# Differential attention over a prompt: ScalarE's hi copy between the two exponentials of a step

## Chip, core and metric

The program runs on one core of a Trainium2 chip, in one launch. TensorE multiplies matrices, VectorE (DVE) and ScalarE (ACT) read the products from PSUM, GpSimd (POOL) works on SBUF alone, SyncE (SP) issues the DMAs. Each engine works through its own list of instructions in order and waits on semaphores. The metric is the time of one execution in microseconds; lower is better.

## The reference, cut to what matters

One step of a two-layer decoder trunk: a convolution layer, then a differential-attention layer, for a prompt of 1024 tokens and for 8 sampled sequences of 4 tokens. The change lies in the prompt's attention: 16 heads of 64 channels and two maps each, 4 heads per key and value group.

```python
def diff_attend(q, k, v, q_pos, k_pos, lam):
    s = jnp.einsum('ntkgch,nskch->nkgcts', q, k, preferred_element_type=jnp.float32) * SCALE
    mask = k_pos[None, :] <= q_pos[:, None]
    s = jnp.where(mask, s, -jnp.inf)
    p = jax.nn.softmax(s, axis=-1)
    a = p[:, :, :, 0] - lam * p[:, :, :, 1]
    return jnp.einsum('nkgts,nskv->ntkgv', a, v.astype(jnp.float32))
```

`c` runs over the two maps. Two softmaxes are taken over the same keys, the second is subtracted with the weight `lam`, and the difference multiplies the values. The tolerance is that of float32, so the kernel splits every operand of a product into a rounded part (hi) and the remainder (lo), and adds three products.

## The kernel before

The convolution layer, the projection of the attention and the rotation come first; then the prompt's attention (the block from line 1639), the samples' attention, the output projection and the last norm.

The attention runs over heads, and a head over 8 query tiles of 128 rows. A tile with up to 512 keys is one unit, a wider one two, so a head has 12 units and the stage 192. The program is a software pipeline of steps, one unit `y` each. Step numbers below count from 0 to 11 within a head. Widths in keys of the units of a head: 128, 256, 384, 512, then for the four wide tiles 512 and 128, 512 and 256, 512 and 384, 512 and 512.

What the engines do in step `y` (each has its own `step` function, and the order in it is the order on the engine):

- **TensorE**: `scores` of unit y for both maps (three products each, L1678, and the mask's product L1684 in a tile's last unit) into two PSUM banks; then `turn` of unit y-6 (`LAG` is 6): up to four 128x128 transposes of the combined weights (L1694) into bank 4 or 5; then, in some steps, `values` (L1712) and `total` (L1720).
- **VectorE**: `maxes`, the row maximum of each map from the scores' banks (L1855), and for a tile's second unit the smaller of both negated maxima (L1859); then `coefficients` of the tile that ended in the step before (L1867 to L1875); then `lo` of unit y-6: the turned group minus its hi part (L1888).
- **ScalarE**: `hi` of unit y-6: the turned group, rounded, from PSUM to SBUF (L1793); then `exp` of unit y for map 0 and for map 1 (L1777), each of which also sums its rows, and the two small `weight` exponentials after a tile's second unit (L1782); in some steps then a copy of queries or values, or `output`, which copies a finished result and squares it (L1800, L1802).
- **GpSimd**: `join`, which scales the two maps and adds them (L1928 to L1935), once per tile.

The scores alternate between two pairs of banks. `scores(y)` waits on `exp_done` for both exponentials of unit y-2, since they read the banks that it overwrites. `exp` waits for its row maximum (`mx_done`, or `run_done` for a tile's second unit). `hi` waits for `turn` (`tg_done`), `lo` for `hi` (`hi_done`), and `turn` of a group for the `lo` of the group two before it (`lo_done`). The first 15 steps and the last ones stand outside a loop over the groups, whose body is 48 steps.

Of the kernel before, what the change touches and what calls it, by code (L numbers as in the profile page):

```python
# [134 lines left out]
def build(nc, a, o):  # L135

    ctx = ExitStack()
    with ctx:
        def sem(name):

            return ctx.enter_context(nc.semaphore(name))
# [470 lines left out]
        class OutProj:  # L612
# [3 lines left out]
            y = [sem(f"y_done{s}") for s in range(2)]  # L616
# [975 lines left out]
        def due(y, top, steps):  # L1592

            return [(j, steps[y - UNITS * j]) for j in range(min(y, top - 1) // UNITS + 1) if y - UNITS * j in steps]

        def tile_of(y):

            j, r = divmod(y, UNITS)
            return (QT * j + r, 0) if r < 4 else (QT * j + 4 + (r - 4) // 2, r % 2)
# [5 lines left out]
        def tgroups(x):  # L1605

            j, i = divmod(x, QT)
            first = 12 * j + (i if i < 4 else 4 + 2 * (i - 4))
            return [(first + n, 4 * n, min(4, i + 1 - 4 * n)) for n in range(i // 4 + 1)]

        def parts(x):

            return 1 if x % QT < 4 else 2

        def unit_of(x, n):

            return tgroups(x)[n][0]

        def wides(x):

            return 4 * (x // QT) + max(0, x % QT - 4)

        def width(x, n):
            return min(512, P * (x % QT + 1) - 512 * n)

        def score_ap(x, n, c):
            return ps[:, 2 * (unit_of(x, n) % 2) + c, 0:width(x, n)]

        def stat(x, c0, n=1, step=1):
            return stats[:, x % NX, c0:c0 + (n - 1) * step + 1:step]  # L1630
# [8 lines left out]
        with nc.Block() as block:  # L1639
# [107 lines left out]
            def _(act):  # L1747
                def q_hi(g, j):
                    act.wait_ge(qraw_in[j % 2], 16 * (2 * g + j // 2 + 1))
                    if j >= 2:  # L1750
                        act.wait_ge(s_done, 2 * NU * g + 2 * UNITS * (j - 1))
                    act.activation(qhi[j % 2][:, :], qraw[j % 2][:, :], ACT.Copy).then_inc(qhi_ready, 1)

                def k_hi(g, part):
                    keys = slice(512 * part, 512 * part + 512)
                    act.wait_ge(kraw_in, 16 * (g + 1))
                    act.wait_ge(s_done, 2 * NU * g - 2 * (1 - part))
                    act.activation(khi[:, keys], kraw[:, keys], ACT.Copy).then_inc(kvhi_ready, 1)

                def v_hi(g):  # L1760
                    act.wait_ge(vraw_in, 16 * (g + 1))
                    act.wait_ge(pv_done, 2 * GH * g)
                    act.activation(vhi[:, :, :], vraw[:, :, :], ACT.Copy).then_inc(kvhi_ready, 1)

                def exp(g, x, n, c):
                    if n == 0:
                        act.wait_ge(mx_done, 2 * NU * g + 2 * unit_of(x, n) + c + 1)
                    else:
                        act.wait_ge(run_done, 4 * GH * g + wides(x) + 1)
                    if n == 0 and c == 0 and x >= QT:  # L1770
                        act.wait_ge(tg_done, NU * g + tgroups(x - QT)[-1][0] + 1)
                    if n == 0 and c == 1 and x >= 4:
                        act.wait_ge(comb_done, NX * g + x - 3)
                    dst = p0[x % QT] if c == 0 else p1[x % 4]
                    total = N_S + S_STEP * c if parts(x) == 1 else (N_SA, N_SB)[n] + 2 * c
                    peak = N_RUN + c if n else N_NM + 2 * c
                    act.activation(dst[:, 512 * n:512 * n + width(x, n)], score_ap(x, n, c), ACT.Exp,  # L1777
                                   bias=stat(x, peak), accum_out=stat(x, total)).then_inc(exp_done, 1)

                def weight(g, x):  # L1780
                    for c in range(2):
                        act.activation(stat(x, N_E + 2 * c), stat(x, N_NM + 2 * c), ACT.Exp, scale=-1.0,  # L1782
                                       bias=stat(x, N_RUN + c)).then_inc(weight_done, 1)

                def hi(g, y):
                    x, n = tile_of(y)
                    j, i = divmod(x, QT)
                    half = i // 4
                    tg, b0, nb = tgroups(x)[n]
                    if j >= 1 and i % 4 == 0 and n == 0:  # L1790
                        act.wait_ge(pv_done, 2 * (GH * g + j - 1) + half + 1)
                    act.wait_ge(tg_done, NU * g + tg + 1)
                    act.activation(aThi[half][:, b0:b0 + nb, (i % 4) * P:(i % 4 + 1) * P],  # L1793
                                   ps[:, 4 + tg % 2, 0:nb * P].rearrange("p (b n) -> p b n", b=nb),
                                   ACT.Copy).then_inc(hi_done, 1)

                def output(g, j, half):
                    act.wait_ge(pv_done, 2 * (GH * g + j) + half + 1)
                    act.wait_ge(n_done, 2 * (GH * g + j) + half)
                    act.activation(OG[:, bass.ds(GH * g + j, 1), 512 * half:512 * half + 512].rearrange(  # L1800
                        "p o n -> p (o n)"), ps[:, 6 + half, :], ACT.Copy)
                    act.activation(osq[:, :], ps[:, 6 + half, :], ACT.Square).then_inc(oev, 1)  # L1802

                def sums(g, j, half):
                    act.wait_ge(n_done, 2 * (GH * g + j) + half + 1)
                    act.activation(ssq[:, bass.ds(QT * (GH * g + j) + 4 * half, 4)], ps[:, 6 + half, 0:4], ACT.Copy
                                   ).then_inc(ssq_done, 1)

                def step(g, y, top):
                    j = y // UNITS  # L1810
                    if y in (NU - 1, NU) and top > NU:
                        k_hi(g + 1, y - NU + 1)
                    if 0 <= y - LAG < top:
                        hi(g, y - LAG)
                    if y < top:
                        x, n = tile_of(y)
                        for c in range(2):
                            exp(g, x, n, c)
                        if n == 1:
                            weight(g, x)  # L1820
                    if y % NU == NEW_VALUES and y < top:
                        v_hi(g + y // NU)
                    if y % UNITS == NEXT_Q and UNITS * (j + 1) < top:
                        q_hi(g, j + 1)
                    for h, half in due(y, top, OUTPUTS):
                        output(g, h, half)
                    for h, half in due(y, top, SUMS):
                        sums(g, h, half)
# [3 lines left out]
                for y in range(PRE):  # L1832
                    step(0, y, NU)
                with act.Fori(0, NG - 1) as g:
                    for y in range(PRE, NU + PRE):
                        step(g, y, 2 * NU)
                for y in range(PRE, NU + TAIL):
                    step(NG - 1, y, NU)
# [606 lines left out]
```

## Time and profile before

| | us |
|---|---|
| median of 3 runs | 2266.55 (2259.95 to 2269.52) |
| the profiled execution | 2265.3 |
| its span, first to last instruction | 2263.5 |
| the prompt's attention in it | about 1365 to 1843 |

A busy share is the part of a stretch in which an engine executed instructions. In the timelines, a row gives the start in microseconds from the start of the span, the length, the engine, the line, the instruction, what it writes and reads with shapes, and how often it repeats in the row; in brackets stands the engine's idle time before it and what ended that. Neighbouring instructions of ScalarE overlap a little, so the distance between two starts is smaller than the length. `ps` is PSUM, `p` the exponentials, `aThi` and `aTlo` the turned weights' two parts, `stats` the row statistics. The clock is TensorE's granted clock, 1.00 for 2.4 GHz and 0.50 for 1.2 GHz.

### The profile page before, as it was taken

How to read it: one execution, taken by the hardware profiler on the slowest of the kernel's cores; microseconds unless marked ns; L12 is line 12 of the kernel's file. 1: busy time of each engine (PE TensorE's matmuls, PEld its weight loads, DVE VectorE, ACT ScalarE, POOL GpSimd, SP SyncE). 2: the span in 40 equal slices, each digit the busy share in tenths (PEclk: the TensorE clock that was granted, in tenths of full speed). 3: DMA queues.
4: the chain of work that ended last, by engine and by line, in shares of the span. 5: the costliest groups of instructions: out<-in, count | busy, mean ns of one | idle time of the engine just before them, and what ended most of it. 6: DMA issues, size and time to landing. Idle time of an engine off the chain costs nothing. (4 is left out here: it accounts for less than half of the span.)

```text
span 2263.5 us, 36790 instructions
## 1 busy us (share of the span) xinstructions
PE 2064.8 (91%) x12977; PEld 1896.3 (84%) x12977; DVE 1162.0 (51%) x2104; ACT 1003.6 (44%) x2070; POOL 1305.0 (58%) x879
## 2 busy tenths in 40 slices
PE   5999999999968998999999997888888878988998
PEld 4999999999968998999999995666666666758998
DVE  4799999999485003222100007767677754436001
ACT  5565656555443112111221117878777862324111
POOL 3699999999485224444312228877877851225332
PEclk8999999999889998999999997979898988998998
DMA  7111112112233223333432331010000027852221
GB/s 258 44 59 58 54 57 66 57 49 75 85 134 114 66 65 117 106 106 102 130 103 80 99 122 57 20 39 10 31 26 19 1 66 242 257 191 66 78 72 77
DMA packets 183364, 195.73 MB, mean 86 GB/s; under 512 B 12074, under 2 KB 147699, under 8 KB 182611
## 3 DMA queue, kind: packets, MB, share of 16 engines
q1 hardware_dynamic: 183232, 194.12, 27.5%
q8 instruction: 65, 1.06, 0.2%
q14 instruction: 67, 0.55, 0.1%
HBM read 145.46 MB, written 47.63 MB: 85 GB/s over the span
## 5 line engine op out<-in xcount | busy, mean ns | idle before, releaser
L258 PE MATMUL ps<-Hhi,w_hi 128*128 128x352 f32 x2064 | 670.0, 325 | 8.1 <-POOL w_lo L238 8.0
L258 PE MATMUL ps<-Hlo,w_hi 128*128 128x352 f32 x2064 | 663.9, 322 | 0.0
L258 PE MATMUL ps<-Hhi,w_lo 128*128 128x352 f32 x2064 | 663.7, 322 | 0.0
L238 POOL TENSOR_TENSOR w_lo<-w_raw,w_hi 128x1024 fp32r<-128x1024 f32 x116 | 290.3, 2504 | 583.9 <-ACT w_hi L234 583.8
L234 ACT ACTIVATE w_hi<-w_raw 128x1024 fp32r<-128x1024 f32 x116 | 122.5, 1057 | 650.3 <-PE ps L258 401.6
L258 PEld LDWEIGHTS ps<-Hhi,w_hi 128*128 128x128 f32 x2064 | 389.1, 189 | 10.9 <-issue 10.6
L258 PEld LDWEIGHTS ps<-Hlo,w_hi 128*128 128x128 f32 x2064 | 389.8, 189 | 0.0
L258 PEld LDWEIGHTS ps<-Hhi,w_lo 128*128 128x128 f32 x2064 | 388.7, 188 | 0.0
L997 POOL TENSOR_TENSOR pool_acc<-pool_acc,prod 128x512 f32<-128x512 f32 x224 | 321.5, 1435 | 28.5 <-POOL pool_acc L997 1.4
L1777 ACT ACTIVATE p<-ps,stats 128x512 f32<-128x512 f32 (+3 forms) x384 | 220.4, 585 | 37.7 <-DVE stats L1859 18.9
L1855 DVE TENSOR_REDUCE stats<-ps 128x1 f32<-128x512 f32 (+3 forms) x384 | 195.4, 550 | 75.3 <-PE ps L1684 47.4
L909 ACT ACTIVATE prod<-u_pairs,dw_pair_sums 128x512 f32<-128x512 f32 x240 | 162.1, 716 | 123.4 <-POOL pool_acc L997 80.0
L1935 POOL TENSOR_TENSOR p<-p,p 128x128 f32<-128x128 f32 (+7 forms) x128 | 182.5, 1426 | 10.7
L1077 DVE SCALAR_TENSOR_TENSOR ps<-U,dww,ps 128x512 f32<-128x512 f32 (+1 forms) x240 | 178.5, 744 | 0.0
L627 PE MATMUL ps<-Ghi,w_hi 128*128 128x352 f32 x672 | 149.4, 331 | 30.8 <-DVE Glo L736 14.0
L701 DVE TENSOR_TENSOR Y<-ps,xres 128x1056 f32 x16 | 20.1, 1258 | 291.2 <-PE ps L627 291.0
L1087 DVE SCALAR_TENSOR_TENSOR ps<-U,dww,ps 128x512 f32<-128x512 f32 x224 | 167.1, 746 | 1.1
L1678 PE MATMUL ps<-khi,qhi 64*128 64x512 f32 (+3 forms) x384 | 92.8, 479 | 66.3 <-ACT p L1777 52.6
L627 PE MATMUL ps<-Glo,w_hi 128*128 128x352 f32 x672 | 147.3, 328 | 0.0
L627 PE MATMUL ps<-Ghi,w_lo 128*128 128x352 f32 x672 | 146.7, 326 | 0.0
L627 PEld LDWEIGHTS ps<-Ghi,w_hi 128*128 128x128 f32 x672 | 116.8, 193 | 34.0 <-issue 17.3
L1339 DVE TENSOR_TENSOR klo<-kraw,khi 128x512 fp32r<-128x512 f32 x8 | 6.2, 790 | 245.0 <-ACT khi L1334 235.9
(270 smaller groups left out, 3617.1 us busy)
## 6 DMA issues: line engine op xcount, KB each, us to landing
w_raw<-conv_w_in SPq DMA_DIRECT2D x48, 512.0 KB, 3.7
w_raw<-attn_w_in SPq DMA_DIRECT2D x40, 512.0 KB, 4.7
kpage<-cache_k SPq DMA_DIRECT2D x64, 256.0 KB, 2.9
vpage<-cache_v SPq DMA_DIRECT2D x64, 256.0 KB
res<-Y SPq DMA_DIRECT2D x2, 4224.0 KB, 17.7
gate<-sg SPq DMA_DIRECT2D x16, 528.0 KB, 5.1
sgl<-gate SPq DMA_DIRECT2D x16, 528.0 KB, 3.6
xres<-res SPq DMA_DIRECT2D x16, 528.0 KB, 3.7
```

The source lines that it names most:

```text
L234: act.activation(whi[s][:, :, :], raw[s][:, :, :], ACT.Copy).then_inc(w_hi, 1)
L238: pool.tensor_tensor(wlo[s][:, :, :], raw[s][:, :, :], whi[s][:, :, :].bitcast(F32), ALU.subtract).then_inc(w_lo, 1)
L258: mm = pe.matmul(ps[:, 3 * dst + c, 0:CH], w[:, k, :], r(k)[:, c * CH:(c + 1) * CH], start=start and k == 0 and w is whi[s] and r is rhs_h ...
L627: mm = pe.matmul(ps[:, 3 * d + c, 0:CH], w[:, kk % KD, :], r[:, kk, c * CH:(c + 1) * CH], start=(kk == 0 and w is wh and r is Ghi), stop=( ...
L909: act.activation(prod[r % 4][:, :], us[j % 2][:, q:q + HALF], ACT.Copy, scale=dws[:, j, q:q + 1]).then_inc(prod_ready, 1)
L997: pool.tensor_tensor(pacc[j % 2][:, :], pacc[j % 2][:, :], prod[r % 4][:, :], ALU.add).then_inc(prod_used, 1)
L1077: dve.scalar_tensor_tensor(out=acc[0][:, 0:n], in0=uk, scalar=wk, in1=acc[0][:, 0:n], op0=ALU.mult, op1=ALU.add).then_inc(a_tap, 1)
L1087: dve.scalar_tensor_tensor(out=acc[1], in0=uk, scalar=wk, in1=acc[1], op0=ALU.mult, op1=ALU.add).then_inc(b_tap, 1)
L1678: mm = pe.matmul(dst[c], ql[s][rows_, i * P:(i + 1) * P], kr[rows_, 512 * n:512 * n + w], start=m == 0, stop=m == 2 and not masked)
L1777: act.activation(dst[:, 512 * n:512 * n + width(x, n)], score_ap(x, n, c), ACT.Exp, bias=stat(x, peak), accum_out=stat(x, total)).then_inc ...
L1855: dve.tensor_reduce(stat(x, N_NM + 2 * c + n), score_ap(x, n, c), AX.X, ALU.max, negate=True).then_inc(mx_done, 1)
L1935: pool.tensor_tensor(a[:, 0:w], a[:, 0:w], b[:, 0:w], ALU.add).then_inc(comb_done, 1)
```

## The change

In `step` of ScalarE, `hi` of unit y-6 stood ahead of both exponentials of unit y. It now stands between them: map 0's exponential, `hi`, map 1's exponential. No instruction is added or taken away, and no wait: the same instructions stand in another order on ScalarE, and each keeps the wait that it had. The lists of the other engines stay as they are.

```diff
@@ step, on ScalarE
                     if y in (NU - 1, NU) and top > NU:
                         k_hi(g + 1, y - NU + 1)
+                    if y < top:
+                        x, n = tile_of(y)
+                        exp(g, x, n, 0)
                     if 0 <= y - LAG < top:
                         hi(g, y - LAG)
                     if y < top:
-                        x, n = tile_of(y)
-                        for c in range(2):
-                            exp(g, x, n, c)
+                        exp(g, x, n, 1)
                         if n == 1:
                             weight(g, x)
```

ScalarE before, at the start of the loop's body, steps 3 and 4 of a head (`p_3_8866` and `p_4_8867` take map 0, `p_3_8862` map 1):

```order
L1793 ACTIVATE aThi_8852<-ps 128x3x128
L1767 ISA
L1771 REGISTER_ALU
L1777 ACTIVATE p_3_8866,stats<-ps,stats 128x512
L1767 REGISTER_ALU
L1773 ISA
L1777 ACTIVATE p_3_8862,stats<-ps,stats 128x512
L1792 REGISTER_ALU
L1793 ACTIVATE aThi_8852<-ps 128x4x128
L1767 REGISTER_ALU
L1771 REGISTER_ALU
L1777 ACTIVATE p_4_8867,stats<-ps,stats 128x512
```

ScalarE of the change at the same place:

```order
L1771 ISA
L1777 ACTIVATE p_3_8866,stats<-ps,stats 128x512
L1792 REGISTER_ALU
L1793 ACTIVATE aThi_8852<-ps 128x3x128
L1767 REGISTER_ALU
L1773 ISA
L1777 ACTIVATE p_3_8862,stats<-ps,stats 128x512
L1767 REGISTER_ALU
L1771 REGISTER_ALU
L1777 ACTIVATE p_4_8867,stats<-ps,stats 128x512
L1792 REGISTER_ALU
L1793 ACTIVATE aThi_8852<-ps 128x4x128
```

In each step map 0's exponential has moved ahead of the hi copy; map 1's still comes after it.

ScalarE from the end of step 10 through step 11 (`p_7_8870` is map 0, `p_3_8862` map 1), with what the change takes out and puts in:

```order
 L1802 ACTIVATE osq<-ps 128x512
+L1769 REGISTER_ALU
+L1777 ACTIVATE p_7_8870,stats<-ps,stats 128x512
 L1792 REGISTER_ALU
 L1793 ACTIVATE aThi_8852<-ps 128x128
-L1769 REGISTER_ALU
-L1777 ACTIVATE p_7_8870,stats<-ps,stats 128x512
-L1777 ACTIVATE p_3_8862,stats<-ps,stats 128x512
-L1782 ACTIVATE stats<-stats 128x1 x2
-L1792 REGISTER_ALU
-L1793 ACTIVATE aThi_8852<-ps 128x4x128
+L1777 ACTIVATE p_3_8862,stats<-ps,stats 128x512
```

The hi copy of one block that followed the square of the output now follows map 0's exponential.

VectorE, the same before and after, from `lo` of step 3 through the maxima and `coefficients` to `lo` of step 4:

```order
L1888 TENSOR_TENSOR aTlo_8854<-ps,aThi_8852 128x3x128
L1854 REGISTER_ALU
L1855 TENSOR_REDUCE stats<-ps 128x1
L1854 REGISTER_ALU
L1855 TENSOR_REDUCE stats<-ps 128x1
L1871 TENSOR_REDUCE stats<-stats 128x1
L1872 RECIPROCAL stats<-stats 128x1
L1886 REGISTER_ALU
L1888 TENSOR_TENSOR aTlo_8854<-ps,aThi_8852 128x4x128
```

Nothing has moved here: the `lo` of a step stands ahead of the maxima of the next.

## Rows read from the trace of the kernel before

**Rows 1.** Attention stage: us, busy PE, PEld, DVE, ACT, POOL, clock, DMA.

```profile
1365.00:1843.00 478.00, 411.15 (x2735) 303.62 (x2734) 345.68 (x1097) 378.39 (x1194) 389.38 (x399) 0.88 0.07 23
```

**Rows 2.** Waits, 1380 to 1830: total us, times, longest.

```profile
PEld ps L1678 <- ACT p L1777: 69.9, 85, 2.5
...
ACT aThi L1793 <- PE ps L1694: 60.2, 60, 2.8
...
DVE aTlo L1888 <- ACT aThi L1793: 25.5, 31, 1.4
```

**Rows 3.** Timeline, ScalarE, steps 1 to 6: start, us, instruction, idle before.

```profile
1698.92 0.47 ACT L1777 ACTIVATE p<-ps,stats 128x256 f32<-128x256 f32 x1 [0.53 <-DVE stats L1855]
...
1701.26 0.59 ACT L1777 ACTIVATE p<-ps,stats 128x384 f32<-128x384 f32 x1
...
1703.31 0.68 ACT L1777 ACTIVATE p<-ps,stats 128x512 f32<-128x512 f32 x1
...
1703.97 0.69 ACT L1777 ACTIVATE p<-ps,stats 128x512 f32<-128x512 f32 x1
...
1705.18 0.68 ACT L1777 ACTIVATE p<-ps,stats 128x512 f32<-128x512 f32 x1
...
1705.84 0.69 ACT L1777 ACTIVATE p<-ps,stats 128x512 f32<-128x512 f32 x1
...
1707.46 0.62 ACT L1793 ACTIVATE aThi<-ps 128x512 fp32r<-128x512 f32 x1
1707.94 0.41 ACT L1777 ACTIVATE p<-ps,stats 128x128 f32<-128x128 f32 x1
...
1709.44 0.69 ACT L1777 ACTIVATE p<-ps,stats 128x512 f32<-128x512 f32 x1
```

**Rows 4.** Timeline, VectorE, steps 2 to 6.

```profile
1701.41 0.69 DVE L1888 TENSOR_TENSOR aTlo<-ps,aThi 128x512 fp32r<-128x512 f32 x1 [0.16 <-ACT aThi L1793]
1702.53 1.29 DVE L1855 TENSOR_REDUCE stats<-ps 128x1 f32<-128x512 f32 x2 [0.43 <-PE ps L1684]
...
1703.87 0.54 DVE L1888 TENSOR_TENSOR aTlo<-ps,aThi 128x384 fp32r<-128x384 f32 x1
1704.32 1.28 DVE L1855 TENSOR_REDUCE stats<-ps 128x1 f32<-128x512 f32 x2
...
1708.12 0.69 DVE L1888 TENSOR_TENSOR aTlo<-ps,aThi 128x512 fp32r<-128x512 f32 x1 [1.21 <-ACT aThi L1793]
1708.72 1.28 DVE L1855 TENSOR_REDUCE stats<-ps 128x1 f32<-128x512 f32 x2
```

**Rows 5.** Timeline, TensorE: the scores of steps 5 and 6.

```profile
1704.80 0.33 PE L1678 MATMUL ps<-khi,qhi 64*128 64x128 f32 x2 [0.15 <-ACT p L1777]
...
1706.67 0.50 PE L1678 MATMUL ps<-khi,qhi 64*128 64x512 f32 x2 [0.66 <-ACT p L1777]
```

**Rows 6.** Timeline, ScalarE, steps 9 to 11.

```profile
1690.35 0.58 ACT L1777 ACTIVATE p<-ps,stats 128x384 f32<-128x384 f32 x1 [0.15 <-DVE stats L1859]
...
1692.99 0.69 ACT L1777 ACTIVATE p<-ps,stats 128x512 f32<-128x512 f32 x1
...
1695.11 0.69 ACT L1777 ACTIVATE p<-ps,stats 128x512 f32<-128x512 f32 x1 [0.20 <-DVE stats L1859]
...
1695.79 0.68 ACT L1777 ACTIVATE p<-ps,stats 128x512 f32<-128x512 f32 x1
```

**Rows 7.** Timeline, VectorE, steps 10 and 11.

```profile
1691.13 1.29 DVE L1855 TENSOR_REDUCE stats<-ps 128x1 f32<-128x512 f32 x2 [0.18 <-PE ps L1678]
...
1693.60 1.28 DVE L1855 TENSOR_REDUCE stats<-ps 128x1 f32<-128x512 f32 x2
```

**Rows 8.** Timeline, TensorE: the scores of the next head's step 1.

```profile
1696.61 0.39 PE L1678 MATMUL ps<-khi,qhi 64*128 64x256 f32 x2 [1.58 <-ACT p L1777]
```

**Rows 9.** Two heads, one per stretch, columns as in Rows 1.

```profile
1540.52:1571.74 31.22, 27.71 (x178) 21.05 (x177) 21.54 (x70) 23.69 (x76) 24.44 (x26) 0.84 0.05 17
...
1667.53:1694.60 27.07, 23.56 (x178) 17.50 (x177) 21.52 (x70) 23.48 (x76) 24.42 (x26) 1.00 0.06 20
```

## The prediction, made before the changed kernel ran

> **What bounds the kernel now.** I read the busy times by stretch first: the change acts in the prompt's attention alone, 478 us of the span. There TensorE is busy 411 us, GpSimd 389, ScalarE 378 and VectorE 346 at a mean clock of 0.88 [rows 1]. No engine is full, so waits between engines set the pace. In the table of waits, TensorE's scores wait 69.9 us in 85 places for an exponential (at the weight load, which comes first), ScalarE's hi copy waits 60.2 us in 60 places for the transposes, and VectorE's `lo` waits 25.5 us in 31 places for the hi copy [rows 2]. The first is the wait that can lengthen the stage. The second is what the change fills. The third tells who suffers when the copy comes later.
>
> Then I read the timelines of a head in which the clock stays at 1.00. TensorE waits for an exponential in two places. Place A: the scores of steps 5 and 6 start at 1704.80 and 1706.67, each after a wait for `p` [rows 5], right after the second exponentials of steps 3 and 4, which start at 1703.97 and 1705.84 [rows 3]. Place B: the scores of the next head's step 1 start at 1696.61 after 1.58 us of waiting [rows 8], 0.82 after step 11's second exponential began at 1695.79 [rows 6]. Between the places the timeline shows TensorE going from one product to the next, so there a later exponential costs nothing.
>
> **What the change can give.** The scores of a unit need both exponentials of the unit two before. The coefficients need both row sums. Nobody waits for map 0's exponential alone, so its earlier start is worth something only if map 1's then ends earlier too. That happens only where ScalarE stood waiting for late transposes while a maximum was ready.
>
> **What it moves, step by step.** Instructions, durations, DMAs and their queues stay; GpSimd and SyncE issue what they did. Moved is the hi copy, behind one exponential and behind the wait for that exponential's maximum; queued behind the same wait are map 1's exponential and whatever the step adds. VectorE's list has `lo` ahead of the next step's maxima. So a chain closes that ran beside the exponentials until now: exponential 0, hi copy, `lo`, next maximum, next exponential 0.
>
> Its pieces for 512 columns: from an exponential to the next instruction 0.66 (1703.31 to 1703.97) [rows 3]; from the hi copy's start at 1707.46 [rows 3] to `lo` at 1708.12 0.66 [rows 4]; from there to the maximum at 1708.72 0.60 [rows 4]; from there to the exponential at 1709.44 0.72 [rows 3]. The sum is 2.64 a step. Without the exponential it was 1.98, against a mean step of 27.07 / 12 = 2.26 in this kind of head [rows 9]. The chain was under the mean step and now is over it; the bracket "1.21 <-ACT aThi" at 1708.12 [rows 4] shows that the old one already ended a wait of VectorE once.
>
> Place A. Step 1's exponential waits 0.53 for its maximum [rows 3]; a copy of about 0.3 ran in that time and now comes after. So step 2's exponential starts at 1701.26 - 0.48 (four blocks, 1707.46 to 1707.94) + 0.3 = 1701.08 [rows 3], and its 384 columns hold ScalarE 0.56 (0.59 long, less the overlap). Copy 1701.64, `lo` 1702.30 (was 1701.41), maximum of step 3 1702.90 (was 1702.53) [rows 4], exponential 1703.62 (was 1703.31) [rows 3], copy of three blocks (0.38) 1704.28, second exponential 1704.66 (was 1703.97): 0.7 late, and so are the scores of step 5. `lo` of step 3 comes at 1704.83 (was 1703.87), the maximum of step 4 at 1705.28 (was 1704.32) [rows 4], its exponential at 1706.00 (was 1705.18), the copy at 1706.66, the second exponential at 1707.14 (was 1705.84) [rows 3]. The scores of step 6 are 1.3 late, and TensorE has nothing else to do meanwhile.
>
> Place B, in the old place's times. Step 9's exponential stays at 1690.35 [rows 6]; copy 1690.91, `lo` 1691.57, maximum of step 10 1692.17 (was 1691.13) [rows 7], exponential 1692.89, copy 1693.55, second exponential 1694.03 (was 1692.99) [rows 6]; `lo` 1694.21, maxima of step 11 1694.81 (was 1693.60) [rows 7]. Step 11 needs both maxima and the smaller of them, 1.51 after the first begins (1693.60 [rows 7] to 1695.11 [rows 6]): exponential 1696.32, one-block copy, second exponential 1697.16 (was 1695.79): 1.37 late, and so is the next head's step 1.
>
> Together 2.7 a head at full clock. The delays of `lo` reach nobody else: a transpose needs the `lo` of two steps earlier, which still ends a microsecond before, and the values take it later still. GpSimd's joins get their coefficients as much later as the steps move, and with 389 of 478 us busy [rows 1] it has room. If that cover were gone, a step would lose up to the 0.9 by which `lo` of step 2 moved.
>
> Where the clock reads 0.50 at a head's start, TensorE is behind and steps 1 and 2 have time to spare; the chain then begins at step 3. With its exponential unmoved, step 4's comes 0.66 + 0.55 + 0.45 + 0.72 = 2.38 after it (0.55 and 0.45 for three blocks, the latter from 1703.87 to 1704.32 [rows 4]), against 1.87 before (1703.31 to 1705.18) [rows 3], and the copy adds 0.48: at most 1.0, of which I take 0.8. Such a head loses 0.8 + 1.3 = 2.1. Of 15 stretches, one a head from the second on, with the two in rows 9 as samples, nine read a mean clock below 0.9 and six 0.97 or 1.00. Six heads at 2.7, less place B of the last head, which no head follows, are 14.8; nine at 2.1 are 18.9; the first, whose copies begin in step 6, counts 1: 35 us.
>
> The clock is the open cost. The nine heads have a fall at their start, the six have none. A head with one takes 31.22 at a mean clock of 0.84, one without 27.07 at 1.00 [rows 9]: 4.1, less the 0.6 by which the change costs less there, 3.5. In the rows the falls come after TensorE's waits at the head's boundary, which is where place B adds waiting. Bounds: none of the six other entries falls, 0; all six, 21; below zero if a shifted wait spares one, which I don't exclude but have no row for. I take three of six, 10. Sum 35 + 10 = 45 on the profiled execution's 2265.3: 2310. The median of the three runs is 1.3 higher, which is within what I can't tell.
>
> How long an exponential holds ScalarE is a term of the chain: 0.66 in the rows, its row sum read out included [rows 3]. The Trainium skill (ScalarE: Activation LUTs, What ACT_TABLE_LOAD costs) gives 280 ns and 0.833 ns a column with a pointer bias, and 93 ns of overlap between neighbours: an estimate of 0.61. By it the six exponentials of the two places would cost 0.05 less each and the whole 5 us less; the row decides.
>
> **Rivals.**
> *The gap is filled (faster).* ScalarE waits 60.2 us in 60 places for transposes [rows 2]; an exponential run there would let the second one end earlier, by the length of a four-block copy, 0.48, at best: 60 x 0.48 = 29. With a third lost to maxima that aren't ready, 20, so 2245. It decides if the maximum is mostly ready before the transposes. For it: the waits are there. Against it: a maximum is ready 0.72 after it begins, and in place A the first exponential already follows the copy at once. The Trainium skill (Perfetto Trace Analysis, Optimization Strategy) advises to find an engine's gaps and make what they wait for start sooner or finish faster; by that rule this result would follow.
> *No change.* ScalarE's copy comes late but VectorE has enough idle time, 132 of 478 us [rows 1], and TensorE's other work covers the rest: 2265, at most 11 off. Against it: two waits for `p` in a row in place A.
> *Half the chain.* Part of the delay is absorbed and no clock falls: two thirds of 35, 2265 + 23 = 2288.
> *The clock falls everywhere.* All six entries, and four falls inside heads, where place A adds idle time: 35 + 21 + 14 = 70, 2335.
> That the change does nothing is excluded: ScalarE's list shows the other order.
>
> **How the numbers follow.** Forecast 0.62 (own range 2297 to 2325), half the chain 0.17 (2277 to 2297), clock everywhere 0.12 (2325 to 2345), no change 0.05, filled gap 0.04. The range 2284 to 2336 leaves out the two last, about a third of half the chain and half of the clock case, some 0.2. Half a percent is 11 us, about what a measurement of this kernel can tell from no change. Faster 0.04, same 0.05, slower 0.91.
>
> **What would show it.** Right: the copy's wait for transposes falls from 60 to under 20 us; VectorE's `lo` waits for the copy in over 100 places instead of 31, over 70 us in all; the scores' wait for `p` grows by 25 us or more; the stage takes about 520 us; a head at full clock takes 29 to 30. Wrong step by step: if `lo` doesn't wait more, the chain isn't there; if it waits and heads at full clock stay at 27, TensorE's work covers it; if these heads lengthen and the sum is off, the clock is, which the count of heads below 1.00 tells. Wrong altogether: the second exponentials of steps 3, 4 and 11 end no later against their scores than before.

## The result, and the profile after

| | before | with the change |
|---|---|---|
| median | 2267.34 us (2259.95 to 2269.52, 4 runs) | 2322.59 us (2318.27 to 2332.01, 4 runs) |
| the profiled execution's span | 2263.5 | 2330.2 |
| the prompt's attention in it | 478 | 547.5 |

The ratio is 1.0255, with a 95% interval of 1.0216 to 1.0295: slower by 55 us. The profiled execution of the changed kernel is the slowest of its four, so sizes are compared by medians, and the profile is read for what waits where.

Stretches of the changed kernel follow, columns as in [rows 1]: the attention, then a head (1596.55 to 1629.50) with the highest clock of all, then the two halves of a usual one.

```profile
1363.90:1911.40 547.50, 446.28 (x2732) 329.42 (x2731) 353.85 (x1097) 378.33 (x1195) 388.45 (x399) 0.81 0.06 21
...
1596.55:1629.50 32.95, 25.68 (x180) 18.89 (x178) 22.65 (x71) 24.28 (x77) 26.40 (x28) 0.95 0.05 16
...
1701.00:1718.00 17.00, 13.28 (x84) 10.40 (x83) 10.38 (x35) 11.70 (x37) 15.29 (x16) 0.80 0.10 31
1718.00:1734.70 16.70, 14.81 (x97) 10.50 (x94) 11.52 (x35) 11.87 (x40) 8.99 (x11) 0.90 0.00 0
```

The attention takes 69.5 us more and the rest of the span 2.8 less, so the whole loss lies in the attention. ScalarE and GpSimd are as busy as before, to a microsecond [rows 1]. The clock went from 0.88 to 0.81, and no head is left at 1.00 in this execution. In the head from 1701.0 to 1734.7 the clock falls in both halves; in the kernel before, that head ran at 1.00 [rows 9].

The waits of the changed kernel from 1380 to 1880 (total, times, longest), which answer to [rows 2]:

```profile
ACT p L1777 <- DVE stats L1856: 110.8, 100, 3.4
PEld ps L1678 <- ACT p L1777: 104.9, 107, 2.5
DVE aTlo L1889 <- ACT aThi L1793: 95.0, 114, 1.3
...
PEld ps L1694 <- DVE aTlo L1889: 5.0, 3, 1.7
```

Two lines of the kernel before for the first and the last of them, from 1380 to 1830:

```profile
ACT p L1777 <- DVE stats L1855: 14.4, 19, 2.1
...
PEld ps L1694 <- DVE aTlo L1888: 7.3, 15, 1.0
```

And what ended ScalarE's idle time ahead of the hi copy, over the whole stage:

```profile
its engine sat idle before it (us, times) until:
  PE ps L1694: 5.0, 3
```

The wait that the change fills has all but gone: 5.0 us in the whole stage, where it was 60.2 in the middle of it alone. In its place `lo` waits for the copy 114 times in place of 31 (the line numbers after the edit are one higher), the exponentials wait for their maximum 100 times in place of 19, and the scores wait 35 us longer for exponentials. The transposes, which wait for `lo` too, wait no longer than before: 5.0 us against 7.3.

Place A and place B of the changed kernel in the head around 1600. The clock is 1.00 through both, and 0.50 for 3.4 us between them, from the scores at 1598.86 that end place B. ScalarE first (place B is at the top):

```profile
1591.26 0.58 ACT L1777 ACTIVATE p<-ps,stats 128x384 f32<-128x384 f32 x1 [1.22 <-DVE stats L1860]
...
1591.83 0.59 ACT L1793 ACTIVATE aThi<-ps 128x512 fp32r<-128x512 f32 x1
...
1593.78 0.69 ACT L1777 ACTIVATE p<-ps,stats 128x512 f32<-128x512 f32 x1 [0.43 <-DVE stats L1856]
...
1594.46 0.59 ACT L1793 ACTIVATE aThi<-ps 128x512 fp32r<-128x512 f32 x1
...
1597.19 0.69 ACT L1777 ACTIVATE p<-ps,stats 128x512 f32<-128x512 f32 x1 [0.50 <-DVE stats L1860]
...
1598.02 0.69 ACT L1777 ACTIVATE p<-ps,stats 128x512 f32<-128x512 f32 x1
...
1606.90 0.69 ACT L1777 ACTIVATE p<-ps,stats 128x512 f32<-128x512 f32 x1 [0.79 <-DVE stats L1856]
...
1609.28 0.69 ACT L1777 ACTIVATE p<-ps,stats 128x512 f32<-128x512 f32 x1 [0.55 <-DVE stats L1856]
...
1610.44 0.69 ACT L1777 ACTIVATE p<-ps,stats 128x512 f32<-128x512 f32 x1
```

VectorE of the changed kernel at the same times:

```profile
1592.46 0.69 DVE L1889 TENSOR_TENSOR aTlo<-ps,aThi 128x512 fp32r<-128x512 f32 x1 [1.23 <-ACT aThi L1793]
1593.06 1.28 DVE L1856 TENSOR_REDUCE stats<-ps 128x1 f32<-128x512 f32 x2
...
1606.18 1.29 DVE L1856 TENSOR_REDUCE stats<-ps 128x1 f32<-128x512 f32 x2
...
1608.09 0.56 DVE L1889 TENSOR_TENSOR aTlo<-ps,aThi 128x384 fp32r<-128x384 f32 x1 [0.50 <-ACT aThi L1793]
1608.57 1.28 DVE L1856 TENSOR_REDUCE stats<-ps 128x1 f32<-128x512 f32 x2
```

TensorE of the changed kernel, the scores of the next head's step 1 and of steps 5 and 6:

```profile
1598.86 0.58 PE L1678 MATMUL ps<-khi,qhi 64*128 64x256 f32 x2 [1.88 <-ACT p L1777]
...
1608.78 0.33 PE L1678 MATMUL ps<-khi,qhi 64*128 64x128 f32 x2 [0.49 <-ACT p L1777]
...
1611.27 0.50 PE L1678 MATMUL ps<-khi,qhi 64*128 64x512 f32 x2 [1.27 <-ACT p L1777]
```

The chain can be walked in the brackets. At place B, an exponential at 1591.26, the copy at 1591.83, `lo` at 1592.46 after 1.23 us of waiting for the copy, the maximum at 1593.06, the next exponential at 1593.78 after waiting for that maximum: 2.52 us, for a step whose first exponential has 384 columns. From step 9's first exponential to the scores that end the place it takes 7.60 us (1591.26 to 1598.86) against 6.26 before (1690.35 [rows 6] to 1696.61 [rows 8]): 1.34 more. At place A, from the maxima of step 3 to the scores of step 6, it takes 5.09 (1606.18 to 1611.27) against 4.14 (1702.53 [rows 4] to 1706.67 [rows 5]): 0.95 more.

The stretch between the two places in which the clock is down, columns as in [rows 1]:

```profile
1598.70:1602.10 3.40, 3.24 (x16) 2.73 (x17) 2.46 (x13) 2.59 (x13) 2.61 (x4) 0.51 0.00 0
```

It begins where TensorE's wait of 1.88 us for the exponential ends. From the scores of step 1 to the maxima of step 3 TensorE goes from one product to the next in both kernels, and this takes 7.32 us (1598.86 to 1606.18) against 5.92 at 1.00 (1696.61 [rows 8] to 1702.53 [rows 4]): the fall costs 1.40 us here.

### The profile page after: what moved, and what is told of

It reads as the page before. It is cut to its first block and busy times, and to the rows that moved or that the text cites. A ratio compares the mean times of both kernels' runs of the same rounds, so it can differ in the third digit from the quotient of the medians.

```text
span 2330.2 us, 36790 instructions
## 1 busy us (share of the span) xinstructions
PE 2101.5 (90%) x12977; PEld 1922.2 (82%) x12977; DVE 1172.7 (50%) x2104; ACT 1003.5 (43%) x2070; POOL 1303.5 (56%) x879
## 5 line engine op out<-in xcount | busy, mean ns | idle before, releaser
L1889 DVE TENSOR_TENSOR aTlo<-ps,aThi 128x512 fp32r<-128x512 f32 (+1 forms) x192 | 107.0, 558 | 108.8 <-ACT aThi L1793 107.6
L1678 PEld LDWEIGHTS ps<-khi,qhi 64*128 64x128 f32 x384 | 40.6, 208 | 135.4 <-ACT p L1777 111.1
```

What stands on the lines that cost most here:

```text
L1678: mm = pe.matmul(dst[c], ql[s][rows_, i * P:(i + 1) * P], kr[rows_, 512 * n:512 * n + w], start=m == 0, stop=m == 2 and not masked)
```

## The experiments

The diffs are cut to what changes: some conditions on the step, and the calls of `keep_busy` at first, are left out. Theory 1: the moved copy closes the chain exponential 0, hi copy, `lo`, next maximum, and the clock falls come from the waits that it adds. Theory 2: the copy only delays the second exponential of its own step. All were timed beside the kernel before, whose median was 2265.36 us beside the first four runs, then 2265.31, 2261.46 and 2264.66.

**The chain lengthened.** The copy goes behind both exponentials.

```diff
 exp(g, x, n, 0)
-hi(g, y - LAG)
 exp(g, x, n, 1)
 if n == 1:
     weight(g, x)
+hi(g, y - LAG)
```

> The hi copy behind both exponentials of a step, the rest as in the changed kernel. Theory 1 (chain through lo and the next maximum): the chain holds a second exponential, 2.64 + 0.66 = 3.30 us a step where it binds, so slower again by 4 to 8 us a head: 2322 + 65 to 130 = 2385 to 2450, lo waits for the copy in nearly every step. Theory 2 (the copy between the exponentials delays the second one): nothing stands ahead of the exponentials any more, so 2267 or below, about 2255.

2393.63 us, ratio 1.0559 (1.0523 to 1.0595): as theory 1 had it, and theory 2 is refuted, since here nothing stands ahead of either exponential. The waits from 1380 to 1960:

```profile
DVE aTlo L1889 <- ACT aThi L1793: 214.1, 173, 2.2
...
ACT p L1777 <- DVE stats L1856: 144.3, 113, 3.9
...
PEld ps L1694 <- DVE aTlo L1889: 35.1, 59, 3.2
```

`lo` now waits for the copy in 173 places, and the exponentials still wait for the maxima behind it. Not all of the time goes that way: the transposes wait 35.1 us for the late `lo`, which they hardly did in the changed kernel, and the stage's clock reads 0.76.

**The clock held up, in either order.** Products of the identity by itself go into a PSUM bank that is idle in that step. In steps 11 and 0 this is the bank of the first half's values, in steps 4 and 5 that of the second. They follow the transposes. The changed order gets 5, 5, 7 and 10 of them in steps 4, 5, 11 and 0, the order of before 3, 4 and 8 in steps 5, 11 and 0.

```diff
+def keep_busy(g, y, count):
+    half, since = (0, 23) if y % UNITS in (11, 0) else (1, 27)
+    j = (y - since) // UNITS
+    if j >= 0:
+        pe.wait_ge(ssq_done, 2 * (GH * g + j) + half + 1)
+        for n in range(count):
+            pe.matmul(ps[:, 6 + half, (n % 4) * P:(n % 4 + 1) * P], ident, ident, start=True, stop=True)
```

> The changed kernel, with products of the identity by itself into a PSUM bank that is free at the time, on TensorE in steps 4, 5, 11 and 0 of a head (5, 5, 7 and 10 of them), where it waits for exponentials. They compute nothing that is used. If some 20 of the 55 us are the clock that falls after these waits and the chain is the rest: heads return to clock 1.00 and to about 30 us, 2322 - 9 x 4 - 20 = 2265 to 2290. If the clock has no part: the clock or the time stays, 2322 to 2335.

> The kernel before with the same products in steps 5, 11 and 0 (3, 4 and 8). If the nine heads with a fall lose about 4 us each to it: 2267 - 36 = 2231, between 2225 and 2245, all heads near 27 to 30 us at clock 1.00. If the falls have another cause than the waits: 2267 to 2275. The difference between this run and the one with the changed order is the chain alone: theory 1 35 us or more, theory 2 under 15.

The changed order gave 2291.93 us, ratio 1.0117 (1.0081 to 1.0154); the order of before 2247.32, ratio 0.9914 (0.9887 to 0.9941). Both came out a little above what was expected. Each is compared with the kernel before that was timed beside it. The changed order is 26.6 us longer with the products and 55.2 without, so they regain 28.7; in the order of before they regain 18.0. Between the two orders lie 44.6 us, with the clock of the stage at 0.94 and 0.95. One head each, first with the changed order:

```profile
1423.11:1452.94 29.83, 29.38 (x232) 23.68 (x231) 21.76 (x70) 23.51 (x76) 24.34 (x26) 1.00 0.06 19
```

and with the order of before:

```profile
1652.30:1679.37 27.07, 26.91 (x208) 20.96 (x207) 21.52 (x70) 23.49 (x77) 24.43 (x26) 1.00 0.06 21
```

27.07 is also what such a head takes without the products [rows 9], so they cost nothing there. The order costs 2.76 us a head, and 16 heads make 44.

A part of the 2.76 is the products' own, because the changed order has 27 of them a head and the order of before 15. Without products, the scores at the two places start 0.82 to 0.84 us after the second exponential that they wait for, before (1705.84 [rows 3] to 1706.67 [rows 5], 1695.79 [rows 6] to 1696.61 [rows 8]) and after (1610.44 to 1611.27, 1598.02 to 1598.86). In the head with the changed order and the products, ScalarE and TensorE at step 1 and at step 6 (a product of the identity shows as two instructions):

```profile
1424.60 0.69 ACT L1789 ACTIVATE p<-ps,stats 128x512 f32<-128x512 f32 x1
...
1425.70 0.39 PE L1679 MATMUL ps<-khi,qhi 64*128 64x256 f32 x2
...
1435.87 0.69 ACT L1789 ACTIVATE p<-ps,stats 128x512 f32<-128x512 f32 x1
...
1435.82 1.28 PE L1731 MATMUL ps<-small 128*128 128x128 f32 x10
1437.03 0.51 PE L1679 MATMUL ps<-khi,qhi 64*128 64x512 f32 x2
```

Here the distances are 1.10 and 1.16, and the scores begin when the products end. So up to 0.6 us of the 2.76 are the products', and the order accounts for 2.1 a head at the least: between 34 and 44.6 us in the whole.

**The two places apart.** The changed order in some steps only, with the products.

```diff
+if y % UNITS not in BETWEEN:   # (1, 2, 3, 4), or (9, 10, 11)
+    hi(g, y - LAG)
 exp(g, x, n, 0)
-hi(g, y - LAG)
+if y % UNITS in BETWEEN:
+    hi(g, y - LAG)
 exp(g, x, n, 1)
```

> The changed order in steps 1 to 4 of a head alone, the order of before in the others, with the unused products (5, 5, 4 and 8 in steps 4, 5, 11 and 0). Theory 1 by the prediction's place A: a head at clock 1.00 takes 27.07 + 1.3 = 28.4 us, 28.1 to 28.7, the whole 2247 + 16 x 1.3 = 2268, 2260 to 2275. If the two places are not separate (a delay in the one is covered in the other, or needs it): under 27.4.

> The changed order in steps 9 to 11 of a head alone, with the unused products (3, 7 and 10 in steps 5, 11 and 0). Theory 1 by the prediction's place B: a head at clock 1.00 takes 27.07 + 1.4 = 28.4 us, 28.1 to 28.8, the whole 2247 + 15 x 1.4 = 2268, 2260 to 2275. Together with the run of place A the two sums make the 2.77 us by which a head at clock 1.00 grew under the whole change. If the places are not separate: under 27.4.

Place A: 2267.0 us, ratio 1.0027 (1.0012 to 1.0042). Place B: 2265.97, ratio 1.0017 (1.0004 to 1.003). A head at clock 1.00 with place A alone:

```profile
1667.28:1695.63 28.35, 28.34 (x222) 22.56 (x221) 21.65 (x70) 23.52 (x77) 24.37 (x26) 1.00 0.06 20
```

and with place B alone:

```profile
1662.20:1690.71 28.51, 27.91 (x218) 22.07 (x217) 21.41 (x70) 23.59 (x76) 24.41 (x26) 1.00 0.06 20
```

1.28 and 1.44 over 27.07, together 2.72 of the 2.76. In the whole the two lie 23.6 and 22.6 us above the order of before with products (5.5 and 4.5 longer than the kernel before beside them, against 18.0 shorter), together 46.1 where the full change has 44.6. So the two places are separate and carry the whole cost. Of place B's 1.44, up to 0.28 are again the products': the scores of step 1 start 1.10 us after the second exponential (1663.69 to 1664.79).

**The chain opened.** `lo` moves behind the maxima of the next step, in either order on ScalarE.

```diff
 maxes(g, *tile_of(y))
+if 0 <= y - LAG - 1 < top:
+    lo(g, y - LAG - 1)
 ...
-if 0 <= y - LAG < top:
-    lo(g, y - LAG)
```

> The changed order on ScalarE, with one more edit on VectorE: lo of a unit moves behind the maxima of the next step, so it no longer stands between the hi copy and the next maximum. Theory 1 (the chain exponential 0, hi copy, lo, next maximum, next exponential 0 made the loss, and the clock falls followed from it): the chain is open, so most of the 55 us come back: 2275, between 2255 and 2290, heads at full clock about 27.5 us, several heads again at clock 1.00. Theory 2 (the loss is local: the copy delays the second exponential inside its own step, VectorE has no part in it): 2310 or more.

> The order of before on ScalarE, and on VectorE lo of a unit behind the maxima of the next step. It prices that edit by itself. Theory 1 (the changed order costs by the chain through lo, and what is left in the run with the changed order and the late lo, 2292, is half the late lo itself and the falls that come with it): 2275 to 2290. Theory 2 (what is left there is the copy's delay of the second exponential inside its step): 2265 or less, since no maximum waits for lo any more.

The changed order gave 2291.6 us, ratio 1.0091 (1.0061 to 1.0121), just outside the range, with one head at 1.00 where several were expected. The order of before gave 2273.56, ratio 1.0029 (1.0012 to 1.0045). Beside the kernel before they are 26.2 and 8.2 us longer. So the late `lo` brings back 29 of the 55 us, costs 8 in the order of before, and leaves 18 between the orders. Clock falls lay in both, more in the first (0.85 in the stage against 0.89), so the 18 could not be called local yet.

> The changed order, lo behind the next maxima, and the unused products that keep TensorE busy (3, 5 and 8 in steps 5, 11 and 0). With the clock held up, heads at clock 1.00 show what is left once the chain is open: theory 1, 27.1 to 27.6 us against 29.84 with lo at its old place, the whole 2250 to 2260; theory 2, 28.5 us or more, the whole 2270 or more.

> The order of before, lo behind the next maxima, and the same unused products. Both theories: heads at clock 1.00 at 26.9 to 27.3 us, the whole 2243 to 2252; its distance to the run with the changed order is the copy's local delay alone.

2286.96 (ratio 1.0079, 1.0053 to 1.0104) and 2285.71 (1.0075, 1.0051 to 1.01). The first misses theory 1's range and lies in theory 2's, the second misses what both expected, and the pair is 1.2 us apart where theory 2 would have had at least 18 (2270 less 2252). Neither theory can be read from it, because the products set the pace here. With the late `lo`, TensorE waits ahead of the transposes, and the products behind them come on top of that wait. In the order of before with products, at the start of a head:

```profile
1680.22 0.66 PE L1695 MATMUL ps<-small,p 128*128 128x128 f32 x4 [0.79 <-DVE aTlo L1900]
...
1680.72 1.95 PE L1731 MATMUL ps<-small 128*128 128x128 f32 x16
1682.60 0.39 PE L1679 MATMUL ps<-khi,qhi 64*128 64x256 f32 x2
```

and without products:

```profile
1672.48 0.66 PE L1694 MATMUL ps<-small,p 128*128 128x128 f32 x4 [1.40 <-DVE aTlo L1888]
...
1673.33 0.39 PE L1678 MATMUL ps<-khi,qhi 64*128 64x256 f32 x2 [0.19 <-ACT p L1777]
```

There the scores follow the transposes' start by 0.85 us, here by 2.38. The last pair puts the products ahead of the transposes.

```diff
+if y < top and y % UNITS in FILL:   # {4: 2, 5: 2, 11: 1, 0: 8}
+    keep_busy(g, y, FILL[y % UNITS])
 if 0 <= y - LAG < top:
     turn(g, y - LAG)
```

> The changed order and the late lo, with the unused products ahead of the transposes, where TensorE now waits for lo (2, 2, 1 and 8 in steps 4, 5, 11 and 0), in place of behind them, where they lay on the path (heads of 29.4 us in either order). Theory 1 (with the chain through lo open the order on ScalarE costs next to nothing): heads at clock 1.00 at 27.3 to 27.7 us, as in the order of before, and the whole within 6 us of its twin with the order of before. Theory 2 (the copy's local delay costs by itself): heads at clock 1.00 longer by 0.8 us or more than in the twin, the whole by 13 us or more.

> The twin with the order of before on ScalarE: late lo, the same products ahead of the transposes. Both theories: heads at clock 1.00 at 27.3 to 27.6 us as the two of the run without the products, the whole at 2274 less what the falls cost there, 2250 to 2262.

The changed order gave 2265.59 us (ratio 1.0008, 0.9997 to 1.0019), the order of before 2266.36 (1.0009, 0.9996 to 1.0021). A head at clock 1.00 of the first:

```profile
1663.97:1691.98 28.01, 26.71 (x204) 20.58 (x204) 21.54 (x72) 23.41 (x76) 24.31 (x26) 1.00 0.06 19
```

and of the second:

```profile
1663.40:1691.00 27.60, 26.90 (x204) 20.66 (x204) 21.70 (x70) 23.55 (x77) 24.40 (x27) 1.00 0.06 19
```

With the chain open and the clock mostly up, the orders are 0.8 us apart in the whole, inside the spread, and 0.4 us in a head; with `lo` at its old place it was 2.76. Two things qualify this. The head of the first lies above the 27.3 to 27.7 that was expected, and the first run had the higher clock in the stage, 0.94 against 0.92, so some 0.4 us a head may stay with the order. And with the late `lo` a head takes 27.60 in place of 27.07 in the order of before, so a small local delay could be covered by that. Both runs came out above the 2250 to 2262 that was expected of the second. The transposes' wait for the late `lo`, 1.40 us in the head shown without products, is the likely reason, but it was not timed apart.

**A version that beats both.** The order of before and `lo` at its old place, with the products, and more of them at the start of the second head of a group, where TensorE waits for the values' lo part: 10 in step 1, as below, and 3 more in step 0.

```diff
+if y < top and y % NU == UNITS + 1:
+    keep_busy(g, y, 10)
 for h, part in due(y, top, VALUES):
     values(g, h, *part)
```

> The order of before with the unused products, and more of them where the four first heads of a group still fell to clock 0.50: 10 ahead of the values of step 1, 3 more in step 0. If the falls in those heads come from TensorE's wait for the values' lo part, heads 5, 9 and 13 go from 31 to 35 us to about 30, the whole from 2247 to 2235, between 2228 and 2245. If these products only delay the values: 2247 to 2255.

2242.3 us, ratio 0.9889 (0.9857 to 0.9922) to the kernel before. One such stretch, from the hi copy of step 11 to that of the next head, first in the run with fewer products:

```profile
1500.07:1534.13 34.06, 30.16 (x194) 22.68 (x193) 22.13 (x68) 23.66 (x76) 25.35 (x25) 0.85 0.15 50
```

and then in this run, with its whole stage:

```profile
1497.71:1529.33 31.62, 28.26 (x220) 22.22 (x219) 22.04 (x68) 23.46 (x77) 25.37 (x25) 1.00 0.17 54
...
1360.60:1816.20 455.60, 431.18 (x3226) 332.36 (x3225) 344.98 (x1097) 376.69 (x1195) 388.50 (x399) 0.97 0.08 25
```

The head is at 1.00, but 1.6 us longer than the 30 that was expected.

## Why the prediction was right, and where its sizes were off

**The mechanism.** Forecast 2310, measured 2322.59, inside the range. The chain is shown four ways: lengthened by an exponential it cost more, opened at `lo` the order cost 0.8 us in the whole, its two places were priced apart, and `lo` waits for the copy where the prediction said it would. The clock falls do come from the waits, as the prediction had it: with products in the waits, the time at 0.50 in the stage goes from 206 us to 62 with the changed order and from 114 to 48 with that of before.

**Place A and place B.** Worked out at 1.3 and 1.37 a head, measured at 1.28 and 1.44, the latter with up to 0.28 of the products in it; without products place B is 1.34. One piece inside A did not show in the head read above: the clock is at 0.50 as that head starts, TensorE is behind, the maxima of step 3 start with their scores, not behind a late `lo`, and the chain begins at step 3. For that case the prediction had 0.8 to 1.0, and the rows give 0.95. The prediction overlooked that place B holds a second wait, ahead of the scores of step 0: 0.88 us at 1693.82 before, 1.42 at 1595.77 after. Its sum goes from exponential to exponential and is not changed by that.

**The sum of the chain** was set at 35 us, with 2.1 for heads with a fall. With the clock held up it is 34 to 44.6, at 2.1 to 2.76 for every head. The runs cannot place it more closely, because the products take part in the pace.

**The clock** is the term that was mis-sized: three more heads with a fall, 10 us. The prediction assumed that three of the six heads without a fall would take one. In the profiled execution all six do (they read 0.78 to 0.95), and many heads fall twice, once at each place: the trace's record of the clock has 28 stretches at 0.50 in the attention, 206 us in all, where the kernel before has 13 and 114. Of the 55.2 us, the order leaves to the clock, as an estimate, between 10.6 (55.2 less 44.6) and 21 (55.2 less 34). The forecast came out near partly by luck, since the count of falls behind it was wrong: 2322.59 lies midway between its 2310 and the 2335 of the rival in which the clock falls everywhere, and 2.4 us inside the forecast's own range. One fall could be read by itself, 1.40 us for 3.4 us at 0.50; what a longer one costs stays open, and the products remove most of the falls, not all.

**What would show it.** The copy's wait under 20 us: 5.0. `lo` waiting over 100 times and 70 us: 114 and 95.0. The scores' wait up by 25: by 35. A head at full clock at 29 to 30: none ran at full clock, and with the products one takes 29.83. The stage at about 520: 547.5 in an execution 9 us above the median, so too low by some 18; the falls that were not counted are the likely reason.

**The rivals.** The filled gap is refuted as a gain: the gap was filled almost entirely and the time rose. The advice of the Trainium skill (Perfetto Trace Analysis, Optimization Strategy) is to find the gaps of the engine that one optimises for, and to make what they wait for start sooner. The prediction let this rival follow from that advice, which is too much. ScalarE was not that engine, the change filled its gap and brought no transpose sooner, the gap was spare time, and the copy was what VectorE needed early. No change is refuted, and half the chain lies below what was measured. The clock falling everywhere, at 2335, had the picture of the clock right.

**How long an exponential holds ScalarE.** By the rows 0.66, and 0.68 in the changed kernel (1593.78 to 1594.46); by the Trainium skill's figure (ScalarE: Activation LUTs, What ACT_TABLE_LOAD costs) an estimate of 0.61, which would have made the two places 0.3 a head cheaper, 2.4. The rows decide. The measured heads, at 2.1 to 2.76, cannot tell the two apart.

## What to carry to other kernels

Before an instruction is moved into an engine's idle time, follow what it feeds on the other engines' lists: what is late may stand ahead of what the first engine needs next, and a short detour closes into a chain that sets the pace. Starting one of two instructions earlier is worth nothing where every reader waits for both. A wait added to TensorE costs a second time where its clock then falls, so price it with the clock held up as well as without. And if unused products hold the clock up, look whether the engine still waits behind them: where it doesn't, they set the pace themselves and belong to the price.

## What the runs showed that was not expected

Unused products, placed where TensorE waits anyway, regain 23 us of 2265 in the order of before (2242.3), although TensorE was busy for 86% of the stage [rows 1] and no single wait for an exponential at the weight load was longer than 2.5 us [rows 2]. Their place decides: 16 of them a head, behind a wait that has moved ahead of them, cost 12 us (2285.71 against 2273.56).
